# SyncE issues V pages ahead of K pages at each step, and each weight panel one piece later

### What does this kernel compute?

```python
past_k = cache_sb_k[j][page_table].reshape(db, n_pages * cache_sb_k.shape[2], SB_HEADS, SB_HEAD_DIM)
past_v = cache_sb_v[j][page_table].reshape(db, n_pages * cache_sb_v.shape[2], SB_HEADS, SB_HEAD_DIM)
tok, mq, k, v = sb_mixer(h @ w_in_sb[j], sb_bias[j], past_k, past_v)
...
z = jnp.einsum('bqhd,bkhd->bhqk', q[:, i0:i0 + blk], kb) * scale + bias_f
log_fail = jnp.where(mask, jax.nn.log_sigmoid(-z), 0.0)
after = lax.cumsum(log_fail, axis=3, reverse=True) - log_fail
w = jnp.where(mask, jnp.exp(jax.nn.log_sigmoid(z) + after), 0.0)
outs.append(jnp.einsum('bhqk,bkhd->bqhd', w, vb))
...
y = (jax.nn.silu(acc) * val) @ w_down      # acc, val from h @ w_up: the feed-forward of each layer
```

### Which lines change?

At every position SyncE's program now has the V pages before the K pages; what each waits for is as it was. The position at which panel g stands moves from that of piece 2(g - 2), the first piece of the panel two before it, to that of piece 2(g - 2) + 1, the second. This holds for all panels from the third on, in the early stages too.

```diff
             for pos in range(S_POS + 100):
-                while g < 2 * PANELS and piece_position(2 * (g - 2)) <= pos:
+                while g < 2 * PANELS and piece_position(2 * (g - 2) + 1) <= pos:
                     panel(g)
                     g += 1
                 while r < S_PANELS and sample_position(S_PANEL_STEP[r - 4]) <= pos:
...
+                while vn < 64 and (sample_position(S_PANEL_STEP[66 + vn]) if vn < 2 else
+                                   kv_position(9 * ((vn - 2) // 8) + 13 + (vn - 2) % 8)) <= pos:
+                    v_pages(vn)
+                    vn += 1
                 while kn < 64 and (sample_position(S_PANEL_STEP[68 + kn]) if kn < 2 else
                                    kv_position(9 * ((kn - 2) // 8) + 1 + (kn - 2) % 8)) <= pos:
                     k_pages(kn)
                     kn += 1
-                while vn < 64 and (sample_position(S_PANEL_STEP[66 + vn]) if vn < 2 else
-                                   kv_position(9 * ((vn - 2) // 8) + 13 + (vn - 2) % 8)) <= pos:
-                    v_pages(vn)
-                    vn += 1
```

### What did one profiled run look like?

The page is one execution under the profiler, slowest core; times in us unless marked ns, Lnnn a source line. Parts: engine busy times, 40 slices in busy tenths (PEclk is TensorE's granted clock), DMA queues, the critical chain, the costliest instruction groups (busy, mean ns, idle before and its releaser), DMA issues.

```text
span 1919.1 us, 25299 instructions
## 1 busy us (share of the span) xinstructions
PE 1642.3 (86%) x9377; PEld 1257.4 (66%) x9377; DVE 744.6 (39%) x1038; ACT 620.7 (32%) x1056; POOL 557.0 (29%) x522
## 2 busy tenths in 40 slices
PE   6589998875979799888889848998768899999997
PEld 4467665543657566666656536664337899999997
DVE  2650003134477565656647564013321322122121
ACT  3312225122244322342224232244322433243342
POOL 1221222000224223333323224321102344444443
PEclk9887999567989999999989879988878999999999
DMA  7664997732456787969886858620011232333322
GB/s 234 189 210 128 287 305 238 225 110 95 157 171 192 251 264 256 312 207 305 252 257 215 283 190 282 204 104 0 1 44 44 66 89 89 89 95 98 95 78 82
DMA packets 288482, 325.96 MB, mean 170 GB/s; under 512 B 13690, under 2 KB 205808, under 8 KB 288036
## 3 DMA queue, kind: packets, MB, share of 16 engines
q1 hardware_dynamic: 286168, 316.56, 51.8%
q0 software_dynamic: 2192, 7.78, 1.0%
HBM read 315.48 MB, written 8.99 MB: 169 GB/s over the span
## 4 chain that ended last, share of the span: by engine, by line
PE 63%; DVE 13%; DMA 6%; SPq 6%; ACT 5%; issue 4%; POOL 1%; DVEq 0%; ACTq 0%; POOLq 0%
PE PS L455 41%; PE PS L469 4%; SPq L1133 3%; DMA vring<-cache_sb_v 3%; PE PS L414 2%; DVE prod L2116 2%; PE PS L494 2%; SPq L1129 2%; PE PS L404 2%; PE PS L764 2%; DVE scr L2121 2%; PE PS L907 1%; PE PS L1005 1%; DMA kring<-w_ffn_up 1%; DVE scr L1843 1%
## 5 line engine op out<-in xcount | busy, mean ns | idle before, releaser
L1260 POOL TENSOR_TENSOR parts<-wring,parts 128x512 fp32r<-128x512 f32 (+1 forms) x400 | 518.1, 1296 | 1209.3 <-ACT parts L1349 1208.5
L455 PE MATMUL PS<-hh_r,parts 128*128 128x260 f32 (+1 forms) x2880 | 719.4, 339 | 13.4 <-DVE hl_r L1849 11.8
L455 PEld LDWEIGHTS PS<-hh_r,parts 128*128 128x128 f32 x2880 | 496.9, 192 | 105.6 <-issue 48.4
L1349 ACT ACTIVATE parts<-wring 128x512 fp32r<-128x512 f32 (+1 forms) x400 | 248.7, 623 | 897.4 <-PE PS L455 800.1
L455 PE MATMUL PS<-hl_r,parts 128*128 128x260 f32 (+1 forms) x1440 | 464.0, 335 | 0.0
L455 PEld LDWEIGHTS PS<-hl_r,parts 128*128 128x128 f32 x1440 | 276.7, 192 | 27.8 <-issue 1.7
L455 PE MATMUL PS<-E_r,parts 128*128 128x260 f32 (+1 forms) x1584 | 268.1, 329 | 3.4 <-issue 2.4
L455 PEld LDWEIGHTS PS<-E_r,parts 128*128 128x128 f32 x1584 | 232.2, 193 | 44.4 <-issue 19.9
L2116 DVE TENSOR_TENSOR prod<-kring,PS 128x1024 f32<-128x1024 f32 x128 | 150.1, 1213 | 19.3 <-DMA kring<-cache_sb_k 19.1
L2121 DVE TENSOR_REDUCE scr<-prod 128x16 f32<-128x1024 f32 x128 | 149.7, 1212 | 0.0
L2296 DVE TENSOR_TENSOR xT<-xT,PS 128x512 f32<-128x512 f32 (+1 forms) x64 | 44.2, 691 | 239.1 <-PE PS L455 239.1
(11 more groups left out here) (278 smaller groups left out, 1554.8 us busy)
## 6 DMA issues: line engine op xcount, KB each, us to landing
vring<-cache_sb_v SPq DMA_DIRECT2D x256, 256.0 KB, 3.8
kring<-cache_sb_k SPq DMA_DIRECT2D x256, 256.0 KB, 3.7
wring<-w_ffn_up SPq DMA_DIRECT2D x88, 512.0 KB, 5.4
wring<-w_ffn_down SPq DMA_DIRECT2D x16, 1024.0 KB, 5.0
kring<-w_ffn_up SPq DMA_DIRECT2D x12, 1024.0 KB, 10.7
vring<-w_ffn_up SPq DMA_DIRECT2D x10, 1024.0 KB, 11.0
wring<-w_mem_kv SPq DMA_DIRECT2D x8, 1024.0 KB, 6.6
wring<-w_in_gla SPq DMA_DIRECT2D x8, 1024.0 KB, 5.9
```

Source lines behind the costliest of these rows:

```text
L455: last = mm(PS[:, bank + c, 0:w], parts[:, q, a, P * k:P * k + P], x[:, k0 + kk, o:o + w], start=(q == 0 and k == 0 and a == 0 and x is sr ...
L1260: gp.tensor_tensor(part_as(n, 1, src, w), src, part_as(n, 0, src, w), ALU.subtract).then_inc(wlo_ok, 1)
L1349: return fn(dst, src, ACT.Copy)
```

### How long did it take before?

| | before |
|---|---|
| median of 3 runs (lowest, highest) | 1911.52 us (1901.49, 1913.43) |
| the profiled execution: own time, span | 1920.76 us, 1919.1 us |
| busy: PE, DVE, ACT, POOL | 86%, 39%, 32%, 29% |
| mean granted TensorE clock | 0.901 |
| chain of waits: PE, DVE, DMA, SyncE's queue | 63%, 13%, 6%, 6% |
| bytes moved, mean rate | 325.96 MB, 170 GB/s |

### What did the forecast say?

The prediction took TensorE, stopped mostly by late V pages, to set the pace in the paged stage. 35 us regained less 8 us for late K pages and panels gave 27 us off 1911.5, about 1885 us, range 1845 to 1920.

### Did it help?

New time over old: 0.9862, so faster.

| | before | changed |
|---|---|---|
| median (lowest to highest) | 1912.24 us (1901.49 to 1913.43) | 1881.72 us (1879.91 to 1893.27) |
| ratio, 95% interval | | 0.9862 (0.9824 to 0.9899) |
| the profiled execution: own time, span | 1920.76, 1919.1 us | 1881.05, 1879.3 us |
| mean granted TensorE clock | 0.901 | 0.908 |

A forecast was written before the change was run, and what follows sets the result against it.

The forecast's parts named there:

- TensorE loses its time in the paged stage to late V pages: Between about 480 and 1200 us TensorE sets the pace, stopped mostly by late V pages: 58.1 us on its own row.
- these stand behind a K load which waits for VectorE: SyncE stands 161.4 us for VectorE's K reduction, holding V loads whose buffer is free; V first goes out some 3.4 us earlier.
- 60% of those 58.1 us comes back, 35 us: Paged stage: estimated share of TensorE's V page wait that V first removes, 35 us, the forecast's only gain.
- K pages lose little by going last: Paged stage: K is freed last at a step, so issuing it after V should lose little; no separate size.
- a panel moves behind one V and one K group: Paged stage: each weight panel goes out about 7 us plus the wait for VectorE later, which mostly fits.
- nearly three pieces of lead: Paged stage: a panel was issued nearly three pieces, 6 to 7 us each, ahead of its use.
- with late K pages it came to 8 us: Loss taken off the gain for K pages and panels that now come late: 8 us.
- priced the early stages at zero: Outside the paged stretch the order of sample panels and weight panels shifts by one piece, priced at zero.
- The slower path that the forecast named: Panels late at ScalarE and GpSimd, V waits half removed: about 1940 us; slower by over 1% had chance 0.13.
- 80 to 90% busy: DMA's busy share in the middle of the paged stretch, given as why not all of the 58.1 us returns.

### Why the time came out as forecast, and which steps of the forecast were wrong

The main cause of the outcome is two large effects of opposite sign, both of SyncE's order of work. V pages ahead of K pages are worth 66 us: with that alone the kernel took 1843.0 us, against 1909.2 us for the kernel before on the same chip. Weight panels behind the K pages of the paged stage cost 49 us: with panels later only in the first stages the kernel took 1832.4 us, with all of them later 1881.7 us. Moving the panels of the first stages gives about 10 us. 66 less 49 plus 10 is some 27 us; the measured 30.5 us agrees within the 5 us by which the medians of the kernel before differ.

- The forecast said that TensorE loses its time in the paged stage to late V pages, and that these stand behind a K load which waits for VectorE: right. TensorE's wait for V pages fell from 58.1 to 4.6 us.
- It counted that 60% of those 58.1 us comes back, 35 us: the term was mis-sized. V first alone brought 66 us, more than the whole wait. Between the two profiled executions, 74.7 us apart (1919.1 and 1844.4), the wait for V pages is 45.1 us shorter (58.1 to 13.0) and TensorE's busy time 19.0 us (1642.3 to 1623.3, for the same 9377 matmuls); the last 10.6 us lie in its other idle time. The granted clock rose from 0.94 to 0.99 between 600 and 1000 us. A forecast that goes by the wait alone doesn't see that part. With V first but SyncE made to wait for the K slot ahead of it, the kernel took 1881.4 us, so some 38 us are the wait and some 33 us (against 1914.4 us before on that chip) the order of the issues. With the panels later as well, that order alone was worth only 3 us (1945.5 and 1942.3 us), as TensorE's wait for V pages fell by 20.0 us there and its wait for the parts of panels rose by 16.0. One group's issue takes SyncE 3.45 us, with the page numbers' loads, so V first also takes that off V's way. Whether within the 33 us it is this issue time or the order of the data on the DMA engines was not tried apart.
- It said that K pages lose little by going last: right, VectorE's wait for them is 19.1 us before and 19.8 us after.
- It said that a panel moves behind one V and one K group, about 7 us plus the wait for VectorE, and that this mostly fits into nearly three pieces of lead; with late K pages it came to 8 us. This step failed: it costs some 49 us. The lead was there, 18.8 us from a panel's issue to ScalarE's first read of it (median, 600 to 1000 us, before). But 7.8 us of it are the panel's own transfer, which the forecast left out, and with V first TensorE is faster and the lead is only 15.6 us, which leaves 7.9 us. In the changed kernel a panel goes out 10.1 us after its slot is free in place of 2.6, 7.5 us later, and the median panel is read the moment it lands. Putting the panel behind V but ahead of K costs nothing (1830.5 us); behind K as well costs 51 us (1881.7 us). ScalarE then waits 55.3 and 22.4 us for the feed-forward's panels and TensorE 23.9 us for what ScalarE and GpSimd make of them, and TensorE's clock is 0.97 from 600 to 1000 us, where it was 0.99 with the panels in place.
- It priced the early stages at zero: wrong by about 10 us. With the early panels one piece later the kernel took 1832.4 us, without 1843.0 us, and in the changed kernel's trace the paged stage starts 10.9 us sooner. Of that 1.9 us are there at 190 us and 8.8 at 300 us, and from 200 to 300 us the DMA engines are over 90% busy. What fits is that there the sample group's panels go ahead of weight panels that still have time (TensorE waited 3.5 us for those of the feed-forward before, and not at all after). Most of the 10.9 us isn't traced to a wait.
- The time itself came out near the forecast by luck: 35 us for 66, 8 us for 49 and nothing for 10 nearly cancel. The slower path that the forecast named, panels that arrive too late, was real, though not as it was priced (some 45 panels that each stop TensorE for 1 to 2 us): in the changed kernel TensorE stopped 12 times for parts, for up to 6.1 us. With only the panels moved the kernel took 1945.5 us; that this is near the 1940 us given for that path is chance, as that run has no V first in it.

The Trainium skill says in "DMA: Bandwidth & Descriptors", section "Issuing engines are not separate DMA queues", that starting DMAs from several engines saves only the issuing sequencer's time, "which is usually small relative to the DMA itself". Here the trace agrees for one transfer and not for the stream. One page takes 0.86 us of SyncE's time (a quarter of the 3.45 us of a group) against 3.8 us (median) from issue to landing. But transfers overlap: the 1.05 MB of a group take an estimated 3.4 to 4.0 us at the 304 and 262 GB/s measured from 600 to 1000 us, about the 3.45 us that SyncE needs to issue them. At a position with both groups, these and half a panel make about 7.4 us of SyncE's time, where a piece of the prompt with its paged steps took 8.1 us on average before and 7.0 with V first alone (GpSimd took the low part of 99 and of 115 halves, two to a piece, in the 400 us). No run here issues pages from another engine.

### What carries over to other kernels?

In a queue that runs in program order, look at each blocking wait and at what stands behind it: a load whose own buffer is free inherits the wait of the one ahead. What this kernel suggests is to order the loads of a step by when their buffers become free, latest last, and to keep everything with little slack ahead of the wait that blocks longest. With the panels of the first stages later, V, panel, K gave 1830.5 us and panel, V, K 1832.4 us, where V, K, panel gave 1881.7 us; panel, K, V, with the early panels at their old place, which costs 10 us, gave 1909 to 1914 us. Count the slack of a load from its landing, not from its issue, and for the kernel as it will be once the other wait is gone. A change that does two things can hide 49 us of loss under 66 us of gain, so time its parts alone before keeping both.

### What did the runs show of the hardware that was not expected?

Taking away stops of TensorE gave more than their length: with 45 us less waiting for V pages the kernel got 66 us faster, with the mean granted clock of the whole run at 0.914 in place of 0.901. And a busy share of 0.8 of the DMA engines was no limit: at a share of 0.82 they moved 262 GB/s from 600 to 1000 us, and with weight panels issued between V and K pages

```profile
600.00:1000.00 400.00, 386.13 (x1835) 272.84 (x1837) 282.58 (x317) 150.38 (x245) 149.48 (x122) 1.00 0.94 304
```

304 GB/s at a share of 0.94. The rate rose in step with the share (320 and 323 GB/s over the share). The forecast had taken 80 to 90% busy as a reason to give back 40% of the V waits.
